# A decoder layer on one core: attention scores issued four heads ahead instead of two

**Profiler page.** One profiled execution on the slowest core, in us unless ns is written; L12 is line 12 of the kernel. 1 busy time (PEld: TensorE's weight loads), 2 busy tenths in 40 slices (PEclk: granted clock), 3 DMA queues, 4 the chain that ended last, 5 costly groups with the idle time before them and its releaser, 6 DMA issues.

```text
span 902.4 us, 10121 instructions
## 1 busy us (share of the span) xinstructions
PE 796.0 (88%) x3195; PEld 450.2 (50%) x3195; DVE 561.9 (62%) x1396; ACT 433.6 (48%) x1078; POOL 242.8 (27%) x268
## 2 busy tenths in 40 slices
PE   7999999999999999889898997989787877788776
PEld 7999987785455455444343552444232222222221
DVE  5555344123778767777776748787676766666443
ACT  5435555333245554667444445535355353535333
POOL 0000000000143333433343341624333333343310
PEclk9999999999999999999999899999999999999999
DMA  9898532072399999999999999999999999999993
GB/s 332 235 293 288 195 133 94 1 280 93 142 405 421 391 423 421 415 422 421 422 420 421 421 421 410 401 416 423 421 422 421 422 422 421 422 422 421 422 420 133
DMA packets 63317, 314.24 MB, mean 348 GB/s; under 512 B 7899, under 2 KB 12068, under 8 KB 30500
## 3 DMA queue, kind: packets, MB, share of 16 engines
q0 software_dynamic: 36864, 268.45, 71.9%
q1 hardware_dynamic: 25308, 43.61, 13.8%
q10 hardware_dynamic: 1096, 1.59, 1.2%
HBM read 311.01 MB, written 2.62 MB: 348 GB/s over the span
## 4 chain that ended last, share of the span: by engine, by line
PE 42%; DMA 38%; ACT 9%; issue 5%; DVE 5%; POOL 1%; POOLq 0%; ACTq 0%
DMA weights<-in_expert_rows,expert_idx 24%; PE y L1480 10%; DMA qkvb<-in_expert_rows,expert_idx 7%; PE v_bank L1480 7%; DMA mem_k<-in_expert_rows,expert_idx 6%; PE v_bank L1235 4%; PE a_bank L1245 4%; PE h_psum L1235 4%; PE v_bank L1245 3%; PE a_bank L1235 3%; PE h_psum L1245 3%; ACT diag L779 1%; ACT L770 1%; ACT L762 1%; ACT spare_r L676 1%
## 5 line engine op out<-in xcount | busy, mean ns | idle before, releaser
L597 POOL DMA_INDIRECT weights<-in_expert_rows,expert_idx x172 | 161.4, 939 | 260.7 <-PE y L1480 118.1
L770 ACT ACTIVATE gelu<-dots,stat 128x1 f32<-128x1 f32 x256 | 75.3, 294 | 307.0 <-DVE dots L1169 300.6
L1480 PE MATMUL v_bank<-weights,diag 128*128 128x512 f32 x344 | 169.9, 623 | 39.8 <-ACT diag L779 39.8
L1480 PE MATMUL y<-weights,diag 128*128 128x512 f32 x344 | 161.7, 606 | 17.7 <-ACT diag L779 17.5
L1169 DVE CUSTOM_DVE_ANT_0 weights<-a_bank,weights 128x1024 f32<-128x1024 f32 x86 | 105.3, 1224 | 74.9 <-DMA weights<-in_expert_rows,expert_idx 74.8
L1169 DVE CUSTOM_DVE_ANT_0 weights<-h_psum,weights 128x1024 f32<-128x1024 f32 x86 | 105.1, 1223 | 54.7 <-DMA weights<-in_expert_rows,expert_idx 52.6
L597 POOL DMA_INDIRECT qkvb<-in_expert_rows,expert_idx x54 | 51.0, 944 | 316.6 <-DVE expert_idx L1026 234.6
L1480 PEld LDWEIGHTS v_bank<-weights,diag 128*128 128x128 f32 x344 | 61.1, 193 | 144.7 <-ACT diag L779 94.0
L1480 PEld LDWEIGHTS y<-weights,diag 128*128 128x128 f32 x344 | 62.4, 191 | 98.2 <-issue 56.9
L779 ACT ACTIVATE diag<-ident,wgt 128x128 f32<-128x128 f32 x256 | 102.8, 402 | 8.4
L774 ACT ACTIVATE wgt<-gelu,gates 128x1 f32<-128x1 f32 x256 | 75.4, 295 | 8.3
(11 more groups left out here) (288 smaller groups left out, 1281.7 us busy)
## 6 DMA issues: line engine op xcount, KB each, us to landing
weights<-in_w_in SPq DMA_DIRECT2D x5, 2048.0 KB, 32.3
weights<-in_w_xk SPq DMA_DIRECT2D x2, 2048.0 KB, 16.6
weights<-in_w_xv SPq DMA_DIRECT2D x2, 2048.0 KB, 10.7
weights<-in_w_out SPq DMA_DIRECT2D x2, 2048.0 KB, 8.8
weights<-in_w_xq SPq DMA_DIRECT2D x2, 2048.0 KB, 7.9
weights<-in_w_xo SPq DMA_DIRECT2D x2, 2048.0 KB, 11.1
weights<-in_expert_rows,expert_idx POOLq DMA_INDIRECT x172
weights<-in_w_in SPq DMA_DIRECT2D x2, 1024.0 KB, 8.5
```

The costliest lines, as they stand in the source:

```text
L597: pool.indirect_dma_start(ROWS[buffer(n)], None, expert_rows, bass.IndirectOffsetOnAxis(ap=IDX[:, H % 3, k:k + 1], axis=0))\
L770: nc.scalar.activation(gel[:, i:i + 1], dots[:, i:i + 1], ACT.Gelu, scale=rms("root_p", n // SPT)).then_inc(gelu_done, 1)
L1480: ins = nc.tensor.matmul(YP[t][:, b * BLK:(b + 1) * BLK], diag[:, i, :], ROWS[r][:, D + b * BLK:D + (b + 1) * BLK], start=False, stop=last)
```

**Starting point.**

| what | value |
|---|---|
| median time | 906.3 us |
| profiled execution, time | 904.22 us |
| its span | 902.4 us |
| TensorE busy | 796.0 us (88%) |
| VectorE busy | 561.9 us (62%) |
| ScalarE busy | 433.6 us (48%) |
| GpSimd busy | 242.8 us (27%) |
| DMA of the gathers | 268.45 MB, 71.9% of 16 engines' span |
| chain that ended last | TensorE 42%, DMA 38%, ScalarE 9%, issue 5%, VectorE 5% |

**Task.**

```python
h = rmsnorm(x, norm_mix)                            # 256 x 1024
proj = h @ w_in                                     # 3 x 512 MoBA, 3 x 512 FoX, 8 forget gates
# 8 MoBA heads of 64: causal softmax(q k^T / 8 + T5 bias) v   (one key block here)
# 8 FoX heads of 64:  causal softmax(q k^T / 8 + c[t] - c[s]) v, c = cumsum(log sigmoid(f))
x = x + concat(rmsnorm(o_moba), rmsnorm(o_fox)) @ w_out
x = x + memory_cross_attention(rmsnorm(x), rmsnorm(mem), w_xq, w_xk, w_xv, w_xo)   # 4 heads of 256
h = rmsnorm(x, norm_ffn)                            # PEER: 8 retrieval heads, 2 x 128 sub-keys
eidx, g = product_key_top16(h)                      # 16 experts per head, 128 per token
a = gelu(einsum('cd,chkd->chk', h, expert_down[eidx]))
x = x + einsum('chk,chkd->cd', g * a, expert_up[eidx])
out = rmsnorm(x, norm_final)
```

**Change tried.** Scores stand one pair of heads further ahead: pairs 0 and 1 before the first transposes, then pair p+2 where pair p+1 stood. `Ssb`, `Pr` and the minima `nmx` get four buffers instead of two; the transposed probabilities `PT` stay at two, and scores still go through two PSUM banks. The program is built with an explicit 8192-byte DMA descriptor scratch. `job(...)`, `pair(...)` and the loops are as before.

```diff
+AHEAD = 4
+DMA_SCRATCH = 8192
...
     def whole_pair(t, p, between=()):
-        return pair("PT", t, p) + pair("S", t, p + 1) + list(between) + pair("O", t, p)
+        return pair("PT", t, p) + pair("S", t, p + 2) + list(between) + pair("O", t, p)
...
-    main += pair("S", 0, 0) + high(W_HALVES + 1)
+    main += pair("S", 0, 0) + pair("S", 0, 1) + high(W_HALVES + 1)
...
-        main += now[:2] + pair("PT", 0, p) + pair("S", 0, p + 1)
+        main += now[:2] + pair("PT", 0, p) + pair("S", 0, p + 2)
...
-    main += wout[0][:2] + pair("S", 1, 0) + wout[1][:2] + [("o_scale", 0, 1), ("oT", 0, 1)]
+    main += wout[0][:2] + pair("S", 1, 0) + wout[1][:2] + pair("S", 1, 1) + [("o_scale", 0, 1), ("oT", 0, 1)]
...
-        Ssb = sb("s_sb", [P, 2, SEQ])
-        both = sb("probs_and_t", [P, 4, SEQ])
-        Pr, PT = both[:, 0:2, :], both[:, 2:4, :]
+        Ssb = sb("s_sb", [P, AHEAD, SEQ])
+        both = sb("probs_and_t", [P, AHEAD + 2, SEQ])
+        Pr, PT = both[:, 0:AHEAD, :], both[:, AHEAD:AHEAD + 2, :]
...
-                    if n >= 2:
-                        prev = [k for k, v in SN.items() if v == n - 2][0]
+                    if n >= AHEAD:
+                        prev = [k for k, v in SN.items() if v == n - AHEAD][0]
                         act.wait_ge(a_full, AN[("PT",) + prev] + 1)
...
-                    if n >= 2:
-                        dve.wait_ge(p_ready, n - 1)
+                    if n >= AHEAD:
+                        dve.wait_ge(p_ready, n - AHEAD + 1)
...
-    nc = bacc.Bacc("TRN2", target_bir_lowering=False, num_devices=1)
+    nc = bacc.Bacc("TRN2", target_bir_lowering=False, num_devices=1, dynamic_dma_scratch_size=DMA_SCRATCH)
```

More of the change, by code:

```diff
@@ L319, in hybrid_layer @@
         eps = sb("eps", [P, 1])
-        nmx = sb("neg_max", [P, 2])
+        nmx = sb("neg_max", [P, AHEAD])
         xnmx = sb("x_neg_max", [P, 2])
@@ L376, in hybrid_layer @@
         sk_nat = gffn[:, :].rearrange("p (h x) -> p h x", h=PH)
-        brow = Pr[0:NH, :, :].rearrange("p a x -> p (a x)")[:, 0:FDIST]
-        onehot = Ssb[0:N_BUCKETS + 1, :, :].rearrange("p a x -> p (a x)")[:, 0:FDIST]
+        brow = Pr[0:NH, 0:2, :].rearrange("p a x -> p (a x)")[:, 0:FDIST]
+        onehot = Ssb[0:N_BUCKETS + 1, 0:2, :].rearrange("p a x -> p (a x)")[:, 0:FDIST]
         YS = X
@@ L700, in step @@
                     act.wait_ge(v_free, VN[key] + 1)
-                    if n >= 2:
-                        prev = [k for k, v in SN.items() if v == n - 2][0]
+                    if n >= AHEAD:
+                        prev = [k for k, v in SN.items() if v == n - AHEAD][0]
                         act.wait_ge(a_full, AN[("PT",) + prev] + 1)
-                    nc.scalar.activation(Pr[:, n % 2, 0:nk], Ssb[:, n % 2, 0:nk], ACT.Exp,
-                                         bias=nmx[:, n % 2:n % 2 + 1], scale=-1.0,
+                    r = n % AHEAD
+                    nc.scalar.activation(Pr[:, r, 0:nk], Ssb[:, r, 0:nk], ACT.Exp, bias=nmx[:, r:r + 1], scale=-1.0,
                                          accum_out=rsum[:, t, i:i + 1]).then_inc(p_ready, 1)
@@ L716, in step @@
                     act.wait_ge(*freed(("wout", t, 1)))
-                    root(key, X[t], both[:, :, :].rearrange("p a x -> p (a x)") if t else XS[:, :], D)
+                    root(key, X[t], both[:, 0:4, :].rearrange("p a x -> p (a x)") if t else XS[:, :], D)
                 elif name == "xq":
@@ L938, in step @@
                         dve.wait_ge(fm_ready, 1)
-                    if n >= 2:
-                        dve.wait_ge(p_ready, n - 1)
-                    add = B[:, i, SEQ - nk:SEQ] if i < NH else FM[:, SEQ - nk:SEQ]
-                    nc.vector.tensor_tensor_reduce(out=Ssb[:, n % 2, 0:nk], in0=src[:, 0:nk], in1=add,
+                    if n >= AHEAD:
+                        dve.wait_ge(p_ready, n - AHEAD + 1)
+                    add, r = B[:, i, SEQ - nk:SEQ] if i < NH else FM[:, SEQ - nk:SEQ], n % AHEAD
+                    nc.vector.tensor_tensor_reduce(out=Ssb[:, r, 0:nk], in0=src[:, 0:nk], in1=add,
                                                    scale=-1.0, scalar=3e38, op0=ALU.add, op1=ALU.min,
-                                                   accum_out=nmx[:, n % 2:n % 2 + 1]).then_inc(v_free, 1)
+                                                   accum_out=nmx[:, r:r + 1]).then_inc(v_free, 1)
                 elif name == "o_out":
@@ L1352, in step @@
                     for j in range(t + 1):
-                        ins = nc.tensor.transpose(bank[:, j * P:(j + 1) * P], Pr[:, n % 2, j * P:(j + 1) * P],
+                        ins = nc.tensor.transpose(bank[:, j * P:(j + 1) * P], Pr[:, n % AHEAD, j * P:(j + 1) * P],
                                                   ident[:, :])
```

**Predicted.** TensorE's own work was taken to bound the mixer, and full DMA the part from 258 us. A gain of at most about 1 us against two costs summed to 0 to 1 us later: 906.8 us, 80% range 902.5 to 911.

**Outcome.** New time over old: 1.0042, so close to no change.

The change takes 909.22 us (median of 22 runs, 906.86 to 912.98) beside 905.42 us for the kernel before (22 runs); the ratio is 1.0042, 95% interval 1.003 to 1.0054, so it is 3.8 us slower (2.7 to 4.9). The profiled execution took 905.3 us of span instead of 902.4 us.

A forecast was written before the change was run, and what follows sets the result against it.

The forecast's parts named there:

- No gain from the lead: Mixer transposes: none waits for the mixer's own probabilities, so earlier scores gain at most about 1 us, from smoother VectorE and ScalarE order.
- Mixer time goes to the end about one to one: DMA is full from 258 us, so mixer gains or losses move the gathers' start and the end about equally.
- The extra scores at the start: Start of tile 0: second pair of scores waits for VectorE to empty two banks, 0.29 us each, about 0.6 us.
- TensorE's own work sets the pace: Both tiles' attention: TensorE is nearly always busy, with 4.7 us idle in 85 us.
- two small costs: Bank wait at the start, about 0.6 us, and scores missing at tile 1's end, 0.5 to 1 us.
- The lost filling at the end of tile 1: Tile 1's last pairs lose the scores between transposes and products, costing an estimated 0.5 to 1 us.
- The sum: Whole kernel: gain and costs together near zero, 0 to 1 us later.
- The rival, a smaller descriptor scratch that slows the gathers: Last 572 us: fewer gathers in flight, 413 instead of 418 GB/s, 7 us more; slower by over 0.5% had chance 0.12.

**Why the prediction was right, and where its sum was too small.**

The main cause of the measured outcome, 909.22 us instead of 905.42 us (ratio 1.0042, interval 1.003 to 1.0054), is that the scores moved to places in the fixed order of steps where they make TensorE wait or do work early that is not given back later, while the lead that they gain shortens no wait at all. From the first mixer scores to the first w_xo product, which follows the mixer of both tiles, the change takes 124.57 us instead of 121.38 us. That is 3.19 us, 0.35% of the time. With the order of before put back, and the four buffers and the 8 KB descriptor scratch kept, it took 121.40 us, and the whole kernel took 907.81 us beside 907.48 us for the kernel before on that chip.

- **No gain from the lead: right.** The prediction argued that no transpose waits for the mixer's own probabilities. The 1.4 us wait ahead of a transpose, for a bank that cross-attention frees, and the 0.3 us wait of an output product for its transpose stand unchanged after. With tile 0 put back to two heads ahead, and in tile 1, still four ahead, the second pair of scores one quarter of a w_out product earlier, the mixer took 121.82 us, 0.44 us more than before.
- **Mixer time goes to the end about one to one: borne out, as far as the times resolve it.** From the w_xo product to the end it is 689.1 us before and 689.0 us after, and the medians differ by 3.8 us (2.7 to 4.9), where the mixer lost 3.19 us. But this last part took up to 691.7 us in other executions, so that the two agree to 0.1 us is partly luck.
- **The extra scores at the start, 0.6 us for two banks that VectorE must empty: the wait was right, the term was too small.** TensorE waited 0.39 us for the first bank and 0.21 us for the second. But the pair's own work, 0.49 us, and a product of 0.21 us that comes with FoX scores also moved forward there, and the prediction took it that the end of tile 0 would give this work back. It did not: TensorE then waited 0.94 us for weights that ScalarE and VectorE split. Putting tile 0's order back took 1.24 us out of the mixer.
- **"TensorE's own work sets the pace": only half of it.** Being busy 38.80 of 40.00 us did not mean that work taken out of the stretch comes back as time. Between 110 and 141 us the chain that ends last runs through ScalarE's casts and VectorE's subtractions, which TensorE trails closely. From the first of these casts to the end of tile 0's attention it took 36.61 us before and 36.60 us after, with one pair of scores less on TensorE. So moving equal work from one end to the other was not neutral.
- **The step that failed: the list of "two small costs".** It left out a third, the largest: tile 1's second pair of scores was put directly ahead of the scaling and transposes of tile 0's FoX output. VectorE works its program in order and had to evict these scores first, so TensorE waited 1.46 us for the scaled output. Before, the scaling was done 2 us ahead of the transposes. With the pair moved one quarter of a w_out product earlier, the wait was gone and the mixer took 1.49 us less.
- **The lost filling at the end of tile 1, an estimated 0.5 to 1 us: right in kind, a little large.** It measured 0.42 us: with that wait removed tile 1's part, from its first w_out product to the w_xo product, took 67.14 us, and without the change 66.72 us.
- **The sum.** Forecast were 0 to 1 us; the parts measure 1.25 (tile 0) + 1.5 (the wait for the scaled output) + 0.4 (the end) = 3.2 us. That the time stayed inside 902.5 to 911 us, and within the 0.5% that was given 0.78, is owed to the width of the range and not to the sum.
- **The rival, a smaller descriptor scratch that slows the gathers: not seen.** It would have shown as less than 418 GB/s in the long gather stretch (330 to 600 us). That ran at 417 GB/s, and at 417 to 419 GB/s in the four other kernels that were run with this scratch. The Trainium skill, "SBUF — State Buffer", section "SBUF size: 192, 224, or 256?", gives the reserve for DMA descriptors as 16 KiB per partition. In this case a program built with 8192 bytes ran that stretch of the gathers within 1 GB/s of the one built without the setting.

An effect of the buffers and the scratch smaller than 0.2% is not excluded by the times: with the order of before put back, the ratio was 0.9997, interval 0.9977 to 1.0018.

**What to carry to other kernels.**

More lead between producer and consumer pays only where a wait of the consumer for that producer stands in the trace; look for that wait first. Where the engines walk one list of steps in order, a step that is moved is also moved on the engines that empty its banks: see which output stands right behind it on VectorE or ScalarE, and whether TensorE reads that output next. Work taken from a stretch comes back as time only if no other engine's chain trails close behind the busy one.

**What the runs showed of the hardware.**

The first mixer scores began between 91.72 and 94.98 us in the six profiled executions, before any step that differs between the kernels. From there on the mixer repeated itself closely: 54.66 to 54.69 us for tile 0's part in four kernels with the same order there, and 66.72 us twice for tile 1's. So clock times of different executions are compared by differences of marks; the expectations put ahead of the four experiments named clock times, and all missed them by the later start.

The part from the w_xo product to the end is less steady. It took 689.1 us before and 689.0 us with the change, 691.7 us with the order of before put back, 689.2 us with tile 1's second pair moved, and 690.6 us with tile 0 put back to two heads ahead, alone and together with that move. Up to the first gather the six agree to 0.01 us, so the spread arises in the gathers: between 258 and 330 us they moved 403 to 409 GB/s in the four experiments, where before and the change had 413. The five kernels with the smaller scratch span 689.0 to 691.7 us among themselves, so the scratch alone does not set this. Whether the order has a share in it cannot be told from one execution of each kernel, and what sets it was not looked for.
